# One contraction step as five matmuls, four of 384 columns and one of 192, in place of six of 256 and 320

## The diff under test

The two parts of an activation are laid into one tensor, so that one access pattern reaches the last 192 columns of both. The first piece of a product has 384 columns instead of 256. The last 192 columns of xr and of xl are multiplied by wr in one matmul of 384 columns (`both_tails`), which puts wr\*xr and wr\*xl of the tail side by side in PSUM; the fifth matmul is wl times the last 192 columns of xr, which is 192 columns wide. VectorE has to add the two tails at eviction: with `times`, by one more multiplication of 192 columns into `extra` and one addition; with `residual`, by one more multiply-add of 192 columns.

```diff
-CUT = 256
+CUT = 384
+TAIL = T - CUT
...
-    xr = sb("xr", [P, KD, T], F32R)
-    xl = sb("xl", [P, KD, T], F32R)
+    x12 = sb("x12", [P, 2, KD, T], F32R)
+    xr, xl = x12[:, 0], x12[:, 1]
...
+    def beside(u):
+        o = (2 * u + 1) * 512 + TAIL
+        return flat[:, o:o + TAIL]
+
+    def both_tails(u):
+        o = (2 * u + 1) * 512
+        return flat[:, o:o + 2 * TAIL].rearrange("p (a t) -> p a t", a=2)
...
-                            r, q = rhs(tile, k)
-                            for n_, (w_, x_) in enumerate(((wr[s], r), (wr[s], q), (wl[s], r))):
-                                for hf, (x0, x1) in enumerate(((0, CUT), (CUT, T))):
-                                    mm = e.matmul(piece(u, hf), w_[:, a:b], x_[:, x0:x1],
-                                                  start=n_k == 0 and n_ == 0, stop=n_k == kn_ - 1 and n_ == 2)
+                            x = rhs(tile, k)
+                            r, q = (x[:, 1], x[:, 0]) if name == ("out", 1) else (x[:, 0], x[:, 1])
+                            f, l = n_k == 0, n_k == kn_ - 1
+                            e.matmul(piece(u, 0), wr[s][:, a:b], r[:, 0:CUT], start=f, stop=False)
+                            e.matmul(piece(u, 0), wr[s][:, a:b], q[:, 0:CUT], start=False, stop=False)
+                            e.matmul(both_tails(u), wr[s][:, a:b], x[:, :, CUT:T], start=f, stop=False)
+                            e.matmul(piece(u, 0), wl[s][:, a:b], r[:, 0:CUT], start=False, stop=l)
+                            mm = e.matmul(piece(u, 1), wl[s][:, a:b], r[:, CUT:T], start=False, stop=l)
...
+        def times(out, u, wait, by, scale=None):
+            n = wait - CR_TILE
+            e.wait_ge(S("tile_done"), wait)
+            e.wait_ge(S("tile_evacuated"), n - 1 + CR_EVAC)
+            if scale is None:
+                e.tensor_tensor(extra[:], beside(u), by[:, CUT:T], ALU.mult).then_inc(S("extra_made"), 1)
+                e.tensor_tensor(out, unit(u), by, ALU.mult).then_inc(S("unit_made"), 1)
...
+            e.wait_ge(S("extra_made"), n)
+            e.wait_ge(S("unit_made"), n)
+            e.tensor_tensor(out[:, CUT:T], out[:, CUT:T], extra[:], ALU.add).then_inc(S("tile_evacuated"), 1)
...
+        def residual(hj, u, wait, scale):
...
+            e.scalar_tensor_tensor(hj[:, CUT:T], beside(u), scale, hj[:, CUT:T], ALU.mult, ALU.add
+                                   ).then_inc(S("extra_made"), 1)
+            e.wait_ge(S("extra_made"), n)
+            e.scalar_tensor_tensor(hj, unit(u), scale, hj, ALU.mult, ALU.add).then_inc(S("tile_evacuated"), 1)
```

More of the change, by code:

```diff
@@ L172, in build @@
     tiny = sb("tiny", [P, 64])
+    extra = sb("extra", [P, TAIL])
     ZONE = top[0]
@@ L177, in build @@
     z = [ZONE]
-    hr = sb("hr", [P, max(CHUNKS), T], F32R, at=z)
-    hl = sb("hl", [P, max(CHUNKS), T], F32R, at=z)
+    h12 = sb("h12", [P, 2, max(CHUNKS), T], F32R, at=z)
+    hr, hl = h12[:, 0], h12[:, 1]
     X2_AT = z[0]
@@ L184, in build @@
     z = [ZONE]
-    x2r = sb("x2r", [P, KD, T], F32R, at=[X2_AT])
-    x2l = sb("x2l", [P, KD, T], F32R, at=[X2_AT + KD * T * 4])
+    x212 = sb("x212", [P, 2, KD, T], F32R, at=[X2_AT])
+    x2r, x2l = x212[:, 0], x212[:, 1]
     praw = sb("praw", [P, KP, T], at=[X2_AT + 2 * KD * T * 4])
@@ L228, in build @@
     z = [ZONE]
-    oql = [sb(f"oql{i}", [P, TM, T], F32R, at=[ZONE + i * TM * T * 4]) for i in range(2)]
-    okr = [sb(f"okr{i}", [P, TM, T], F32R, at=[ZONE + (2 + i) * TM * T * 4]) for i in range(2)]
+    o12 = sb("o12", [P, 2, 2, TM, T], F32R, at=[ZONE])
+    oql, okr = ([o12[:, a, i] for i in range(2)] for a in range(2))
     oq = [sb(f"oq{i}", [P, TM, T], at=z) for i in range(2)]
@@ L252, in build @@
     nlam = sb("nlam", [P, 8], at=z)
-    lamt = sb("lamt", [P, 128], at=z)
+    lamt = extra[:, 0:128]
     cst2 = sb("cst2", [P, CW2], at=z)
@@ L283, in piece @@
         o = (2 * u + 1) * 512
-        return flat[:, o - CUT:o] if hf == 0 else flat[:, o:o + T - CUT]
+        return flat[:, o - CUT:o] if hf == 0 else flat[:, o:o + TAIL]
+    def beside(u):
[4 more added lines that the diff above has]
+        return flat[:, o:o + 2 * TAIL].rearrange("p (a t) -> p a t", a=2)
     def two(ap):
@@ L306, in x_home, with x_pair @@
         return (x2r, x2l) if m in (2, 3, 6, 7) else (xr, xl)
+    def x_pair(m):
+        return x212 if m in (2, 3, 6, 7) else x12
     def column(buf, j):
@@ L616, in xin @@
         def xin(tile, k):
-            return xr[:, k, :], xl[:, k, :]
+            return x12[:, :, k, :]
         def xin_of(m):
-            r, q = x_home(m)
-            return lambda tile, k: (r[:, k, :], q[:, k, :])
+            x = x_pair(m)
+            return lambda tile, k: x[:, :, k, :]
         def norm_sum(m):
@@ L655, in ffn @@
                 hid += kc_
-                gemm(("down", n, c), lambda tile, k: (hr[:, k, :], hl[:, k, :]),
+                gemm(("down", n, c), lambda tile, k: h12[:, :, k, :],
                      lambda tile, k, hid=hid, kc_=kc_: {0: ("hidden_ready", hid - 1),
@@ L833, in ple @@
         def ple(l):
-            r, q = x_home(4 * l + 3)
-            gemm(("ple", l), lambda tile, k: (r[:, k, :], q[:, k, :]) if tile == 0
-                 else (pr[:, k, :], pl[:, k, :]),
+            x = x_pair(4 * l + 3)
+            gemm(("ple", l), lambda tile, k: x[:, :, k, :] if tile == 0 else h12[:, :, CHUNKS[1] + k, :],
                  lambda tile, k: ("x_ready", KD * (4 * l + 3) + k + 1) if tile == 0 else ("p_split", l + 1),
@@ L1065, in _ @@
         diff_values(N - 1)
-        gemm(("out", 1), lambda tile, k: (okr[k // TM][:, k % TM, :], oql[k // TM][:, k % TM, :]),
+        gemm(("out", 1), lambda tile, k: o12[:, :, k // TM, k % TM, :],
              lambda tile, n: {0: ("mix_ready", KD + 7), 5: ("mix_ready", KD + 8), 6: ("mix_ready", KD + 9),
@@ L1583, in factor @@
             e.wait_ge(S("R_ready"), m + 1)
+        def times(out, u, wait, by, scale=None):
[5 more added lines that the diff above has]
+                e.tensor_tensor(out, unit(u), by, ALU.mult).then_inc(S("unit_made"), 1)
+            else:
+                e.scalar_tensor_tensor(extra[:], beside(u), scale, by[:, CUT:T], ALU.mult, ALU.mult
+                                       ).then_inc(S("extra_made"), 1)
+                e.scalar_tensor_tensor(out, unit(u), scale, by, ALU.mult, ALU.mult).then_inc(S("unit_made"), 1)
+            e.wait_ge(S("extra_made"), n)
+            e.wait_ge(S("unit_made"), n)
+            e.tensor_tensor(out[:, CUT:T], out[:, CUT:T], extra[:], ALU.add).then_inc(S("tile_evacuated"), 1)
         def normed(out, u, wait, scale=None):
+            times(out, u, wait, R[:], scale)
+        def residual(hj, u, wait, scale):
+            n = wait - CR_TILE
             e.wait_ge(S("tile_done"), wait)
[L1588 to L1592, removed]
+            e.nop().then_inc(S("unit_made"), 1)
+            e.scalar_tensor_tensor(hj[:, CUT:T], beside(u), scale, hj[:, CUT:T], ALU.mult, ALU.add
+                                   ).then_inc(S("extra_made"), 1)
+            e.wait_ge(S("extra_made"), n)
+            e.scalar_tensor_tensor(hj, unit(u), scale, hj, ALU.mult, ALU.add).then_inc(S("tile_evacuated"), 1)
         def up_phase(n, c):
@@ L1615, in down_phase @@
                     j = i * 2 + s
-                    e.wait_ge(S("tile_done"), i * 2 + (p.t0 + s + 1 + CR_TILE))
                     hj = h[:, bass.ds(j, 1), :].rearrange("p a t -> p (a t)")
-                    e.scalar_tensor_tensor(hj, unit(s), 0.5, hj, ALU.mult, ALU.add
-                                           ).then_inc(S("tile_evacuated"), 1)
+                    residual(hj, s, i * 2 + (p.t0 + s + 1 + CR_TILE), 0.5)
                     if c == 1:
@@ L1923, in out_and_norm @@
             for j in range(KD):
-                e.wait_ge(S("tile_done"), done_at(name, j))
-                e.tensor_tensor(h[:, j, :], unit(j % 2), h[:, j, :], ALU.add
-                                ).then_inc(S("tile_evacuated"), 1)
+                residual(h[:, j, :], j % 2, done_at(name, j), 1.0)
                 e.wait_ge(S("tile_evacuated"), evac_at(name, j))
@@ L1940, in ple @@
                 e.wait_ge(S("ple_sig"), KD * l + j + 1)
-                e.wait_ge(S("tile_done"), done_at(name, 2 * j + 1))
-                e.tensor_tensor(tu[:], unit(1), sg[:], ALU.mult).then_inc(S("tile_evacuated"), 1)
+                times(tu[:], 1, done_at(name, 2 * j + 1), sg[:])
                 e.wait_ge(S("tile_evacuated"), evac_at(name, 2 * j + 1))
@@ L1957, in constants_of_attention @@
             e.wait_ge(S("cst2_loaded"), 16)
+            e.wait_ge(S("tile_evacuated"), evac_at("qk0", 0))
             lp = W("lam", 0, 256)
             lpv = lp.rearrange("p (a b d) -> p a b d", a=2, b=2)
-            step(e.tensor_tensor(lamt[:].rearrange("p (a d) -> p a d", a=2), lpv[:, :, 0, :], lpv[:, :, 1, :], ALU.mult))
+            step(e.tensor_tensor(lamt.rearrange("p (a d) -> p a d", a=2), lpv[:, :, 0, :], lpv[:, :, 1, :], ALU.mult))
             settle()
```

(2 more changed lines are left out.)

## What the kernel has to compute

```python
def swiglu(x, wi, wo):
    g, u = jnp.split(x @ wi, 2, axis=-1)
    return (jax.nn.silu(g) * u) @ wo
...
for l in range(DEPTH):
    h = h + 0.5 * swiglu(rms_norm(h, W['ffn_norm1'][l]), W['ffn1_wi'][l], W['ffn1_wo'][l])
    hn = rms_norm(h, W['mix_norm'][l])
    if l % 2 == 0:
        mix, st = even_mixer(hn, even_states[l // 2], W, l // 2)     # conv module || mLSTM
    else:
        mix, new_rows = odd_mixer(hn, odd_past[l // 2], W, l // 2, l)  # diff || stick-breaking attention
    h = h + mix
    h = h + 0.5 * swiglu(rms_norm(h, W['ffn_norm2'][l]), W['ffn2_wi'][l], W['ffn2_wo'][l])
    gate = jax.nn.sigmoid(rms_norm(h, W['ple_norm'][l]) @ W['ple_wg'][l])
    h = h + gate * (p[l] @ W['ple_wp'][l])
```

## The kernel as it stood

| what | value |
|---|---|
| median of three executions | 2603.79 us (2598.69 to 2606.19) |
| profiled execution, its own time | 2601.26 us |
| span of the profiled execution | 2599.5 us |
| granted TensorE clock, mean (1 is 2.4 GHz) | 0.977 |
| granted clock from 260 to 520 us, and from 1932.5 to 1933.6 us | 1.00 |
| PE busy | 2497.4 us, 96% of the span, 18512 matmuls |
| matmuls at L598 | 16704, six for each of 2784 contraction steps |
| PEld (weight loads, overlap PE) busy | 2401.3 us, 92% |
| DVE busy | 834.3 us, 32% |
| ACT busy | 759.7 us, 29% |
| POOL busy | 856.0 us, 33% |
| PE L598's longest waits | for POOL wl 21.4 us in total, for DVE kT 16.2 us |

### One profiled run, no edit

The page is one execution under the profiler, slowest core; times in us unless marked ns, Lnnn a source line. Parts: engine busy times, 40 slices in busy tenths (PEclk is TensorE's granted clock), DMA queues, the critical chain, the costliest instruction groups (busy, mean ns, idle before and its releaser), DMA issues.

```text
span 2599.5 us, 44514 instructions
## 1 busy us (share of the span) xinstructions
PE 2497.4 (96%) x18512; PEld 2401.3 (92%) x18512; DVE 834.3 (32%) x1318; ACT 759.7 (29%) x904; POOL 856.0 (33%) x260
## 2 busy tenths in 40 slices
PE   7999999979879999999999999999988999999997
PEld 7999999978479999999999999999965799999997
DVE  3220222784652220223422112221176522202224
ACT  4221224123223221223422122331165532212232
POOL 3334334653013333333333333333200133343332
PEclk9999999989779999999999999999989999999999
DMA  4222213411112212212222222233442122222222
GB/s 149 81 82 90 81 68 107 89 56 66 34 62 93 85 65 97 81 63 91 90 81 89 82 89 87 69 112 116 146 122 82 50 91 81 77 93 77 69 81 77
DMA packets 67048, 220.70 MB, mean 85 GB/s; under 512 B 14022, under 2 KB 31302, under 8 KB 51338
## 3 DMA queue, kind: packets, MB, share of 16 engines
q1 hardware_dynamic: 56112, 202.84, 23.5%
q10 hardware_dynamic: 10842, 16.53, 2.2%
HBM read 208.02 MB, written 11.33 MB: 84 GB/s over the span
## 4 chain that ended last, share of the span: by engine, by line
PE 50%; issue 37%; POOL 7%; DVE 3%; ACT 1%; DVEq 0%; POOLq 0%; DMA 0%
PE ps L598 46%; POOL wl L515 7%; PE ps L987 2%; DVE ps L1685 0%; DVE rows L2024 0%; PE ps L873 0%; PE ps L961 0%; PE ps L1017 0%; PE ps L629 0%; PE ps L687 0%; PE ps L865 0%; DVE tiny L2027 0%; PE ps L1007 0%; DVE h L2195 0%; PE ps L645 0%
## 5 line engine op out<-in xcount | busy, mean ns | idle before, releaser
L515 POOL TENSOR_TENSOR wl<-raw,wr 128x2048 fp32r<-128x2048 f32 (+2 forms) x200 | 808.7, 4043 | 1714.3 <-ACT wr L1096 1714.3
L598 PE MATMUL ps<-xr,wr 128*128 128x256 f32 (+1 forms) x2304 | 501.0, 299 | 37.7 <-POOL wl L515 20.1
L598 PE MATMUL ps<-xl,wr 128*128 128x256 f32 (+1 forms) x2304 | 497.2, 298 | 0.0
L598 PE MATMUL ps<-xr,wl 128*128 128x256 f32 (+1 forms) x2304 | 496.8, 298 | 0.0
L1096 ACT ACTIVATE wr<-raw 128x2048 fp32r<-128x2048 f32 (+1 forms) x200 | 351.5, 1757 | 342.0 <-PE ps L598 268.0
L598 PEld LDWEIGHTS ps<-xr,wr 128*128 128x128 f32 x2304 | 391.0, 191 | 40.5 <-issue 36.0
L598 PEld LDWEIGHTS ps<-xl,wr 128*128 128x128 f32 x2304 | 391.6, 191 | 0.0
L598 PEld LDWEIGHTS ps<-xr,wl 128*128 128x128 f32 x2304 | 391.4, 191 | 0.0
L598 PE MATMUL ps<-x2r,wr 128*128 128x256 f32 (+1 forms) x1664 | 354.6, 294 | 1.4 <-POOL wl L515 1.4
L598 PE MATMUL ps<-x2l,wr 128*128 128x256 f32 (+1 forms) x1664 | 353.5, 293 | 0.0
L598 PE MATMUL ps<-x2r,wl 128*128 128x256 f32 (+1 forms) x1664 | 353.5, 293 | 0.0
(11 more groups left out here) (308 smaller groups left out, 1862.0 us busy)
## 6 DMA issues: line engine op xcount, KB each, us to landing
raw<-in_up SPq DMA_DIRECT2D x88, 1024.0 KB, 4.8
raw<-in_down SPq DMA_DIRECT2D x32, 768.0 KB, 4.2
raw<-in_mixin SPq DMA_DIRECT2D x24, 1024.0 KB, 4.8
raw<-in_down SPq DMA_DIRECT2D x32, 640.0 KB, 3.9
raw<-in_ple SPq DMA_DIRECT2D x16, 640.0 KB, 3.8
raw<-in_mixout SPq DMA_DIRECT2D x8, 1024.0 KB, 4.8
kc<-in_kc SPq DMA_DIRECT2D x32, 256.0 KB, 3.5
vc<-in_vc SPq DMA_DIRECT2D x32, 256.0 KB, 2.9
```

The lines of the kernel that those rows point to most:

```text
L515: e.tensor_tensor(wl[s][:, 0:p.width], raw[s][:, 0:p.width], wr[s][:, 0:p.width].bitcast(F32), ALU.subtract).then_inc(S(f"w_split{s}"), 1)
L598: mm = e.matmul(piece(u, hf), w_[:, a:b], x_[:, x0:x1], start=n_k == 0 and n_ == 0, stop=n_k == kn_ - 1 and n_ == 2)
```

## Timing with the edit

Change in run time: +2.3%.

The changed kernel takes 2664.33 us (median of four, 2659.9 to 2665.03), the kernel before 2604.99 us (2598.69 to 2607.01) beside it. The ratio is 1.0233, 95% interval 1.022 to 1.0246: 59.3 us slower. The profiled execution took 2663.75 us, with a span of 2661.9 us.

The account below looks back on a forecast made before the run. The prediction took TensorE's back-to-back stream of weight matmuls at L598 to bound the kernel. It summed 2604 + 29 (slower steps) + 4 (evictions at hand-overs between phases) = 2637 us, range 2595 to 2655.

Parts of the forecast that it names:

- Dropping one of six matmuls: TensorE's weight matmuls at L598: five matmuls per step, same 1728 columns, 10 ns more per step, +29 us over 2784 steps.
- the gap between matmuls: TensorE's weight matmuls at L598: each matmul costs one column per cycle of 2.4 GHz plus 13 ns.
- the floor under a narrow one: Fifth matmul of a step, 192 columns: the weight load beside it sets a floor near 117 ns per matmul.
- The step before: One contraction step of TensorE's weight matmuls in the kernel before, taken as 0.800 us.
- The step after: One contraction step in the changed kernel: 693 + 117 = 810 ns, 10 ns more than before.
- The step that failed: the evictions: VectorE's two extra 192-column operations per tile, 0.5 to 0.7 us, fit beside the next tile's 6.5 us; 4 us allowed.
- four wide matmuls let loads run ahead: TensorE's step: the load floor does not bind, step 787 ns, kernel 2571 us; chance of any faster result 0.15.
- The risk of a narrow float32r matmul at four cycles a column: Fifth matmul, under 256 columns: 768 cycles for 192 columns, step 1027 ns, kernel about 3240 us; chance 0.08.

## Afterwards

### Why the prediction was right in direction and too small

**The main cause, shown.** The change makes the stream of weight matmuls slower, by 13.1 ns in each of 2784 contraction steps (0.7947 us before, 0.8078 us after, by the starts in the two traces): 36.5 of the 59.3 us. A weight load of 128 columns begins with the matmul before it, and in these traces the next begins no sooner than 0.11 us after it, so a matmul of 192 columns, worth 93 ns by columns and gap, holds its place for 113 ns (0.8067 - 4 x 0.1733 us, from the mean of the steps under 0.83 us). Two runs show it. With the fifth matmul cut from 192 to 128 columns the kernel took 2668.34 us, no less than the changed kernel's 2664.33, where pricing by columns would have given back 74 us. With six matmuls of 384 and 192 in place of 256 and 320, at the same columns, it took 2781.3 us against 2601.99 before. That it is the load, and not a least time of a narrow matmul, is seen in the small float32 products of the kernel before: 8 moving columns over 128 weight columns start every 0.113 us, 32 moving columns over 64 weight columns every 0.059 us. The pieces of 256 and 320 columns were both wide enough to cover a load; the new split puts one piece below it. The Trainium skill, on the page "TensorE: Matmul & The Clock Gate", section "LDWEIGHTS (loading the stationary operand)", prices a weight load by its columns over 1.2, an estimate of 107 ns for 128; the traces here have 0.11 us between loads, in agreement.

**Dropping one of six matmuls.** The forecast took the columns of a step as unchanged at 1728, the gap between matmuls as 13 ns, and the floor under a narrow one as 117 ns, read from a small attention product. All held in kind: the floor is 113 ns. Two sizes were off and partly cancelled. The step before was taken as 0.800 us from one spot; the mean is 0.7947, because only the steps whose activations lie in xr and xl run at 0.800 and the others at 0.788. The step after was taken as 0.810 and is 0.8078. So the term came out as 10 ns (29 us) and measured 13 ns (36.5 us).

**The step that failed: the evictions.** The forecast set VectorE's two extra operations per tile beside "the next tile's 6.5 us" and allowed 4 us, at hand-overs between phases only. With VectorE's evictions put back as before, TensorE's stream unchanged, the kernel took 2640.46 us, so the longer evictions cost 23 us. Some tiles are not 6.5 us long. In the gated embedding every second tile has two contraction steps, 1.6 us, and the eviction beside it grew from one operation of 0.76 us to three, of which the last waits for the other two; TensorE then waited six times in layer 0 alone for the eviction into `tg`, 5.2 us in total where it had not waited for an eviction at all, and that phase went from 69.7 to 78.4 us. The forecast also had no term for the way through the other engines: in this phase ScalarE rounds the next weights only after it has VectorE's new h, and its wait for that grew from 1.8 to 2.4 us in nearly every block. The gated embeddings of both layers hold 13 of the 23 us. The other 10 are spread over phases, none above about 3 us; one part is the wait for an eviction at the start of the first mixer, 2.7 us against 1.3 with the old evictions. The profile before had the share of VectorE at 32%, an average that says nothing of the shortest tile.

**The stalled additions, a symptom more than a cause.** The last operation of an eviction reads both operands from SBUF, and of 111 such additions into `tg` the 97 that began while GpSimd split weights averaged 1.94 us, and every one ended 0.21 to 0.34 us after the split; the other 14 averaged 0.42 us. One of them, with the GpSimd operation first and then VectorE, in the timeline of the changed kernel:

```profile
351.55 4.61 POOL L529 TENSOR_TENSOR wl<-raw,wr 128x2048 fp32r<-128x2048 f32 x1 [8.30 <-ACT wr L1112]
```

```profile
352.97 0.36 DVE L1607 TENSOR_TENSOR extra<-ps,R 128x192 f32<-128x192 f32 x1 [2.37 <-PE ps L616]
353.25 0.75 DVE L1608 TENSOR_TENSOR tg<-ps,R 128x576 f32<-128x576 f32 x1
354.10 2.27 DVE L1615 TENSOR_TENSOR tg<-tg,extra 128x192 f32<-128x192 f32 x1
```

The split ends at 356.16 us, the addition at 356.37; the two operations before it read PSUM and are not touched. The Trainium skill states this on the page "SBUF — State Buffer", section "SBUF: two separate sides": a VectorE instruction with two SBUF inputs and a GpSimd one that reads SBUF lock each other out for whole instructions; the traces show it for VectorE, with the numbers above. Yet with the addition moved to PSUM, so that no operation of an eviction has two operands in SBUF and the addition takes 366 ns, the kernel took 2662.2 us, within 2.2 us of the changed kernel. In the gated embedding of layer 0 TensorE waited for the next split of weights instead (6.3 us in total, 2.9 in the changed kernel), because ScalarE's wait for VectorE's new h, which stands before the rounding of the next weights, stayed at 2.5 us. That the other stalls lie beside tiles long enough to hide them is argued from the unchanged time and was not followed one by one.

**The rivals.** That four wide matmuls let loads run ahead, for 2571 us, is ruled out by the step itself, 0.807 us and not 0.787, and by the run with the fifth matmul at 128 columns, where the time did not fall. The risk of a narrow float32r matmul at four cycles a column, for about 3240 us, did not come: that would be 0.33 us for the narrow matmul, which holds its place for 0.113.

**What stays open.** The stretch between the input and output projections of layer 0, where TensorE works in small pieces, took 111.6 us before, 116.4 after and 119.0 with the old evictions, at granted clocks of 0.73, 0.69 and 0.66. The change does not touch its products, and the differences are not assigned. So it holds 4.8 us of the loss, and 7.4 of the 39 us that the kernel with the old evictions is slower in its trace than the kernel before; that those 39 us come so near to the 36.5 of the steps is in part luck, and the split into 36 and 23 us is good to about 5 us. Part of the 23 us is clock: outside that stretch TensorE was granted 1.2 GHz in place of 2.4 for 68 us in the trace of the changed kernel and for 52 us with the old evictions, where it waited less; what these 16 us cost was not measured apart. In the kernel before, the 1101 undisturbed steps that read xr and xl took 0.800 us (median) and the 1570 that read other tensors 0.788, at the same shapes; the runs don't say why.

### What to carry to other kernels

When a row of columns is cut into pieces for one set of weights after another, keep every piece at least as long as a weight load (here 0.11 us, which with the gap of 13 ns is about 240 columns); counting matmuls or columns alone misprices a split with one narrow piece. Before moving work to an engine that seems idle, look for the shortest tile that this engine serves, and for the engines that wait for its result before they start the next work, not at its share of the span. And when a stall is found, ask what waits right behind it before expecting its whole length back.

### What the runs showed of the hardware that was not expected

- With 128 columns in place of 192, a matmul between wide ones gave nothing back: the pair of it and its successor held 0.29 us in both kernels. The record of a narrow matmul looks short and the delay is booked on the next one, so a pace is read over a whole step.
- The step of six matmuls before took 0.800 us where the activations lay in xr and xl and 0.788 us where they lay in other tensors, with the same shapes; the steps of the changed kernel were 0.807 us in all phases.
- An addition of 0.36 us on VectorE took 1.94 us on the mean beside GpSimd, 97 times over, and with these stalls gone the kernel took 2662.2 us in place of 2664.33, a difference within the noise.
- With weights of 128 columns, small float32 products with 8 and with 64 moving columns started every 0.113 and 0.117 us; the count of moving columns made almost no difference there.
